# Second mixer's attention: mask and position bias added on Pool ahead of the logits instead of by an identity product

### What does this kernel compute?

```python
def block_fn(args):                      # one block of 128 queries
    ...
    score = jnp.where((key_pos[None, :] <= t[:, None])[None], score, -jnp.inf)
    _, sel = lax.top_k(score, topk)      # topk = 128 keys for each query
    ...
    dist = t[None, :, None] - sel
    bias = jnp.swapaxes(rel_bias[t5_bucket(dist)], -1, -2)
    logits = jnp.einsum('bqhd,bqkd->bqhk', qb, k_sel).astype(jnp.float32) * HEAD_DIM ** -0.5
    logits = logits + bias.astype(jnp.float32)
    logits = jnp.where((dist >= 0)[:, :, None, :], logits, -jnp.inf)
    p = jax.nn.softmax(logits, axis=-1).astype(v.dtype)
    o = jnp.einsum('bqhk,bqkc->bqhc', p, v_sel)
    return jnp.einsum('bqhc,hcd->bqhd', o, w_uv)...
```

### What does the change do?

Pool adds the mask and the bias of a group and writes the sum into the group's buffer of `P_sb`. VectorE's fused add and maximum reads that buffer in place of `T_all`. The identity products are gone, and the q k product starts its bank. Pool prepares groups 0 to 2 first, and then, after the scaling of group n, group n + 3, for which it waits until the transposes of group n have been made.

```diff
@@ -431,6 +431,7 @@
         dots_used = sem("dots_used")
         causal = sem("causal")
         masked = sem("masked")
+        biased = sem("biased")
         x_max = sem("x_max")
         x_inv = sem("x_inv")
         x_prob = sem("x_prob")
@@ -749,10 +750,33 @@
                     pool.wait_ge(x_inv, L * NT + t + 1)
                     scale_rows(xP_sb[L][:, t % 3], soft[:, t % 3, 2, :], XH, M).then_inc(x_prob, 1)
                 if L == 1:
-                    for n, (qb, g) in enumerate(attention_groups()):
+                    gs = attention_groups()
+
+                    def masked_bias(n):
+                        qb, g = gs[n]
+                        w = (qb + 1) * P
+                        if n == 0:
+                            pool.wait_ge(ld["bias"], 16)
+                            pool.wait_ge(causal, 2)
+                        elif n < 3:
+                            wait_filled(pool, f"1.xp.{NT - 1}.1")
+                        else:
+                            pq, pg = gs[n - 3]
+                            wait_filled(pool, f"1.pt.{pq}.{pg}.{pq}")
+                        if g == 0 and qb:
+                            pool.wait_ge(masked, qb)
+                        for h in range(4):
+                            ins = pool.tensor_tensor(P_sb[:, n % 3, h, 0:w], T_all[:, 4 * g + h, S - w:S], masks[qb][:, 0:w], ALU.add)
+                        ins.then_inc(biased, 1)
+
+                    for n in range(3):
+                        masked_bias(n)
+                    for n, (qb, g) in enumerate(gs):
                         pool.wait_ge(l_inv, n + 1)
                         pool.wait_ge(l_exp, 4 * (n + 1))
                         scale_rows(P_sb[:, n % 3], soft[:, n % 3, 2, :], 4, (qb + 1) * P).then_inc(l_prob, 1)
+                        if n + 3 < len(gs):
+                            masked_bias(n + 3)
                 pool.wait_ge(tab_ready, 2 * (L + 1))
                 pool.wait_ge(xn_stored, 16 * NT * (L + 1))
                 N = (NP + 1) * L
@@ -1345,19 +1369,12 @@
                         w = (qb + 1) * P
                         if qb == 0:
                             pe.wait_ge(feat_normed, feats[f"1.q.{2 * g + 1}"])
-                        if g == 0:
-                            if qb == 0:
-                                pe.wait_ge(causal, 2)
-                            else:
-                                pe.wait_ge(masked, qb)
                         bs = [open_bank(f"1.l.{qb}.{g}.{h}") for h in range(4)]
-                        for h in range(4):
-                            pe.matmul(bs[h][:, 0:w], identb[:], masks[qb][:, 0:w], start=True, stop=False)
                         for h in range(4):
                             hh = 4 * g + h
                             r0 = slice((hh % 2) * HD, (hh % 2) * HD + HD)
                             pe.matmul(bs[h][:, 0:w], qT[r0, hh // 2, qb * P:(qb + 1) * P], kT[r0, 0:w],
-                                      start=False, stop=True).then_inc(filled, 1)
+                                      start=True, stop=True).then_inc(filled, 1)
 
                     project("xq.0", C_WI)
                     norm_sum("1.k")
@@ -1844,11 +1861,12 @@
                             wait_filled(dve, f"1.pt.{pq}.{pg}.{pq}")
                         elif n == 1:
                             wait_filled(dve, f"1.xp.{NT - 1}.1")
+                        dve.wait_ge(biased, n + 1)
                         for h in range(4):
                             jn = f"1.l.{qb}.{g}.{h}"
                             wait_filled(dve, jn)
                             dve.tensor_tensor_reduce(out=P_sb[:, n % 3, h, 0:w], in0=bank(jn)[:, 0:w],
-                                                     in1=T_all[:, 4 * g + h, S - w:S], scale=1.0, scalar=-3.0e38,
+                                                     in1=P_sb[:, n % 3, h, 0:w], scale=1.0, scalar=-3.0e38,
                                                      op0=ALU.add, op1=ALU.max, accum_out=soft[:, n % 3, 3, h:h + 1])\
                                .then_inc(emptied["dve"], 1)
                         wait_emptied(dve, f"1.l.{qb}.{g}.3")
```

### What did one profiled run look like?

How to read it: one execution, slowest core, us unless ns; L and a number is a source line. 1 busy time by engine, 2 the same in 40 slices (tenths; PEclk the granted TensorE clock), 3 DMA queues, 4 the chain that set the end, 5 groups by cost and what they waited for, 6 DMA issues and landing times.

```text
span 1491.4 us, 16620 instructions
## 1 busy us (share of the span) xinstructions
PE 1385.7 (93%) x6272; PEld 618.7 (41%) x6337; DVE 590.6 (40%) x1084; ACT 326.6 (22%) x632; POOL 103.0 (7%) x199
## 2 busy tenths in 40 slices
PE   7989998999999999999899978976999999999987
PEld 3445456333333334333454555442333333333333
DVE  5555124133333334233649774132334334332334
ACT  4445111101101101111337664110111111110110
POOL 1001000200000000000000132003000000000000
PEclk9999999999999999999999999987999999999999
DMA  9105365999999999999800020737999999999994
GB/s 315 68 0 198 129 263 203 357 428 426 428 426 425 427 428 428 427 427 419 296 0 1 25 93 1 309 152 275 425 428 427 426 427 426 427 427 427 429 426 203
DMA packets 57332, 457.53 MB, mean 307 GB/s; under 512 B 15516, under 2 KB 22220, under 8 KB 32312
## 3 DMA queue, kind: packets, MB, share of 16 engines
q1 hardware_dynamic: 50928, 447.96, 72.8%
q0 software_dynamic: 5504, 8.68, 1.6%
q10 hardware_dynamic: 840, 0.06, 0.0%
HBM read 459.50 MB, written 10.53 MB: 315 GB/s over the span
## 4 chain that ended last, share of the span: by engine, by line
PE 63%; DMA 23%; DVE 8%; ACT 3%; issue 1%; POOL 0%; SPq 0%; ACTq 0%; DVEq 0%; POOLq 0%
PE ps L1480 20%; PE ps L1155 19%; DMA arena<-in_moe_w_up 14%; PE ps L1494 10%; DMA arena<-in_moe_w_gate 9%; PE ps L1502 6%; PE ps L1473 1%; DVE mix L1774 1%; ACT arena L999 1%; DVE small L1773 1%; DVE arena L1850 1%; DMA mix<-scratch_xn,whole 1%; PE ps L1486 1%; DVE xT L1629 1%; DMA gains<-in_norm_ffn 1%
## 5 line engine op out<-in xcount | busy, mean ns | idle before, releaser
L1480 PE MATMUL ps<-arena,xT 128*64 128x512 f32 x2048 | 461.9, 605 | 26.0 <-DMA arena<-in_moe_w_gate 20.5
L1480 PEld LDWEIGHTS ps<-arena,xT 128*64 128x64 f32 x2048 | 151.6, 139 | 319.2 <-issue 319.2
L2086 DVE TENSOR_TENSOR x<-ps,x 128x1024 f32<-128x1024 f32 x120 | 146.5, 1225 | 219.0 <-PE ps L1502 216.7
L1494 PE MATMUL ps<-arena,xT 128*64 128x512 f32 x1024 | 226.8, 595 | 0.0
L1155 PE MATMUL ps<-xT,arena 128*128 128x512 f32 x384 | 170.6, 599 | 1.8 <-DVE xT L1629 1.4
L1502 PE MATMUL ps<-mix,xT 128*128 128x512 bf16 x660 | 157.4, 379 | 6.4 <-issue 4.8
L1494 PEld LDWEIGHTS ps<-arena,xT 128*64 128x64 f32 x1024 | 70.7, 137 | 131.8 <-issue 127.9
L1155 PE MATMUL ps<-arena,mix 128*128 128x512 f32 (+1 forms) x288 | 119.4, 570 | 0.0
L1502 PEld LDWEIGHTS ps<-mix,xT 128*128 128x128 bf16 x720 | 65.5, 98 | 119.5 <-issue 48.7
L1155 PEld LDWEIGHTS ps<-xT,arena 128*128 128x128 f32 x384 | 72.6, 192 | 92.5 <-issue 89.6
L2069 DVE SCALAR_TENSOR_TENSOR xT<-ps,cur,xT 128x512 f32<-128x512 f32 x32 | 24.0, 751 | 207.3 <-PE ps L1480 207.3
(11 more groups left out here) (268 smaller groups left out, 1110.8 us busy)
## 6 DMA issues: line engine op xcount, KB each, us to landing
arena<-in_moe_w_gate SPq DMA_DIRECT2D x64, 2048.0 KB, 32.3
arena<-in_moe_w_up SPq DMA_DIRECT2D x64, 2048.0 KB, 32.0
arena<-in_moe_w_down SPq DMA_DIRECT2D x64, 2048.0 KB, 34.9
arena<-in_w_out SPq DMA_DIRECT2D x2, 4096.0 KB, 13.5
arena<-in_dsa_w_in SPq DMA_DIRECT2D x1, 5120.0 KB, 16.1
arena<-in_w_mem_kv SPq DMA_DIRECT2D x2, 2048.0 KB, 9.0
scratch_xn<-arena SPq DMA_DIRECT2D x8, 512.0 KB, 2.9
scratch_rep<-scratch_bias SPq DMA_DIRECT2D x1, 3840.0 KB, 17.9
```

The source lines that it names most:

```text
L1480: ins = pe.matmul(ps[e * CAP:(e + 1) * CAP, bank, :], tokT[:, k, e * CAP:(e + 1) * CAP], rows_in[u][:, k, :], start=k == 0, stop=k == KD - 1)
L1494: ins = pe.matmul(ps[e * CAP:(e + 1) * CAP, BANK_Y + c, :], hT[:, j, e * CAP:(e + 1) * CAP], rows_down[u][:, j, c * 512:(c + 1) * 512], st ...
L2086: dve.tensor_tensor(x[:, t, :], ps[:, b:b + 2, :].rearrange("p a n -> p (a n)"), x[:, t, :], ALU.add).then_inc(s_, 1)
```

### How long did it take before?

| | |
|---|---|
| runs of before | 1498.46 us median of 3 (1496.92 to 1500.74) |
| profiled execution | 1493.24 us, its span 1491.4 us |
| PE, DVE, ACT, POOL busy in the span | 93%, 40%, 22%, 7% |
| shares of the chain that ended last | PE 63%, DMA 23%, DVE 8%, ACT 3%, POOL 0% |
| mean granted clock of TensorE | 0.976 of full speed |

### What was predicted before the run?

It called TensorE the pace-setter before, then bounded the changed stage by the ring: 15, 9, 2, 18 to 36 and 8.7 us, together 53 to 70 against 55.2; with a 3 us later start and 2 us clock, 1510 us, 1500 to 1523.

### Faster or slower?

Change in run time: +1.1%.

The changed kernel takes 1514.82 us, median of 4 runs (1512.74 to 1519.27), against 1498.24 us for the kernel before beside it: 16.6 us more, ratio 1.0113, 95% interval 1.0086 to 1.0139. The profiled execution's span is 1510.9 us, against 1491.4.

The account below looks back on a forecast made before the run.

Parts of the forecast that it names:

- Slower, 1510 us, between 1500 and 1523: Whole kernel: slower with chance 0.82, at 1510 us, because the attention stage runs about 10 us longer plus 2 us for clock.
- the sum: Attention stage: scales, transposes, handoffs, additions and tail together 53 to 70 us, against 55.2 us before.
- The identity products hold TensorE for 6 us, and TensorE sets the pace: Attention groups: TensorE, busy 52.94 of 63 us, sets the pace; removing the products can give 6 us at most.
- The additions of groups 4 to 11 take 18 us at a scaling's price, 36 us at two reads: Pool in the ring: bias additions of groups 4 to 11 cost 18 us at scaling price, 36 us at two reads.
- Scales 15 us, transposes 9 us, handoffs 2 us: In the ring: scales 1 to 8 take 15 us, eight transpose sets between 9 us, sixteen handoffs 2 us.
- The tail from the last maximum to the end of the last scale is 8.7 us: End of the attention groups: from the last maximum to the end of the last scale takes 8.7 us.
- Group 1 starts 3 us later: Start of the ring: group 1 begins about 3 us later, behind Pool's biases of groups 1 to 3.
- A lower clock, 2 us: TensorE: being less busy, it may be granted a lower clock, for which 2 us are added.
- The other side, 1495 us if the additions hide in Pool's idle time: Pool: additions at one-operand rate hide in idle time, TensorE regains most of 6 us: 1495 us; chance of faster 0.08.

### Why the forecast of a slower kernel held, and which of its terms were off

**The main cause.** (The attention runs in 12 groups, numbered 0 to 11. The stage, below, is the time from the last cross-attention scaling on Pool to the first product of the output projection: 90.6 us in the trace before, 108.7 us in that of the changed kernel.) The change puts Pool's additions into a ring: Pool scales group n, TensorE transposes it, Pool may then add mask and bias of group n + 3 into the buffer that has come free, and only after that it scales group n + 1. The kernel became 16.6 us slower (1514.82 against 1498.24 us). Two runs show both halves of the cause. With the sums written to buffers of their own, so that Pool no longer waits for the transposes, the kernel was 5.9 us above before instead of 16.6, with the same additions; its stage took 98.4 us. With the ring kept and the additions replaced by one-operand copies that leave the mask out, 12.6 us shorter in all, it was 2.6 us above before; its stage took 92.2 us. So in the ring the additions' length counts about in full (12.6 us shorter, 14.0 us less time), as the line scale, transposes, addition leaves no time to hide it.

**Slower, 1510 us, between 1500 and 1523.** The direction and the mechanism held; 11.5 us were forecast and 16.6 us measured, 18.0 us in the stage of the trace. That the total came no further off is in part luck: the sum lacked 7.4 us at the end of the ring and was 2.8 us short on the waits in it, and gave 1.7 us too many to a late start and 2 us to the clock, which in the trace is a part of those waits. The way from the last scale to the output projection, which the forecast took as unchanged, was 1.4 us shorter (3.9 against 5.3 us).

**The identity products hold TensorE for 6 us, and TensorE sets the pace.** This step did not hold. With the products left out and nothing in their place the kernel took 1496.32 us against 1496.94 us, ratio 0.9997 (0.9986 to 1.0008), so by the medians at most 2.1 us came back; in its one trace the stage was 3.2 us shorter. TensorE's work in the window fell by 4 us, from 52.94 to 48.85 us, and its share of busy time had been read as a bound. The chain of work that ended last in the trace before goes round through all engines: between 863.08 and 925.41 us TensorE has 32% of it, ScalarE's exponentials 30%, VectorE's fused add and maximum 22%, Pool 7%, and the identity products alone 4.3%, or 2.7 us. The sum did not suffer, since it went by the ring and gave the 6 us no place.

**The additions of groups 4 to 11 take 18 us at a scaling's price, 36 us at two reads.** They took 28.2 us, in the middle: four of width 512 took 4.50 us, where four scalings take 2.69 us. The Trainium skill ("GPSIMD Engine Reference", section 3.1) puts an addition of two tensors at the floor of one read port, on which Pool's two read streams take turns, and its 4497 ns for 2048 elements gave an estimate of 1.12 us for 512. The trace agrees with the price, with a mean of 1155 ns; that the port is the reason no run here shows.

**Scales 15 us, transposes 9 us, handoffs 2 us.** Scales 1 to 8 took 15.4 us. Pool's waits for the transposes of groups 1 to 8 add up to 13.8 us, where 11 us were forecast, because TensorE ran part of them at a lower granted clock. Two rows by window of the changed kernel show eight transposes each, of groups 2 and 3, and the start of what follows them; the granted clock is the third number from the end:

```profile
874.00:875.09 1.09, 1.09 (x10) 0.92 (x10) 1.02 (x4) 1.09 (x7) 0.00 (x0) 1.00 0.03 8
879.83:881.80 1.97, 1.97 (x10) 1.64 (x10) 0.00 (x0) 0.60 (x1) 0.00 (x0) 0.50 0.00 0
```

At 1.00 (2.4 GHz) they took 1.09 us, at 0.50 (1.2 GHz) 1.97 us. TensorE had waited 0.78 and 2.53 us for Pool ahead of them, yet the transposes of group 8 ran at 1.00 after a wait of 2.65 us, so the wait just ahead does not by itself tell the clock. By the shorter durations the eight sets would take 9.2 us; they took 12.6 us.

**The tail from the last maximum to the end of the last scale is 8.7 us.** The tail itself was right: 8.7 us, from the start of the last group's maxima on VectorE to the end of the last scale at 941.11.

```profile
932.41 0.69 DVE L1868 CUSTOM_DVE_ANT_0 arena<-ps,arena 128x512 f32<-128x512 f32 x1 [1.02 <-PE ps L1376]
```

What failed is the step ahead of it, the largest miss of the sum: the forecast let the last maximum follow the last addition and put nothing between them. That took 7.4 us, from 925.02 to 932.41. The maximum also needs the last group's logits, which TensorE makes behind the transposes of group 9, and those stand behind the scale of group 9, which Pool does after that addition: 2.69 us of scale, 3.4 us of transposes and 1.3 us until the first logits came first.

**Group 1 starts 3 us later.** It started 1.3 us later, after taking off the 1.6 us by which that trace is late already ahead of the stage.

**A lower clock, 2 us.** The granted clock of the stage did fall, from 0.96 to 0.87, and TensorE waited 23.0 us for Pool in it. The longer transposes of groups 1 to 9 come to an estimated 4.9 us of the stage's 18.0 (3.4 us for groups 1 to 8, and 1.45 us for those of group 9, 3.42 against 1.97 us). No run took them away: with the identity products put back the mean granted clock was 0.92 and the stage 108.8 us, but the transposes of groups 1 to 8 still took 12.7 us. So the clock is a likely part of the loss in the ring, and its price is not shown by a run of its own.

**The other side, 1495 us if the additions hide in Pool's idle time.** Even with the ring taken away they did not hide: 1502.84 us, where the kernel before took 1496.94. Pool then works without a stop from 868.46 to 901.92 and is busy 51 us in a window of 67 us, where it was 23 us in one of 63, and the last groups come late. In that kernel's trace a small VectorE instruction, which turns the sign of the row maxima, was held for 4.95 us until Pool's additions were done. With the sign turned by ScalarE instead, the median was still 1502.32 us, though the one trace, of the fastest run, has a stage of 94.1 us, 4.3 us shorter than with the instruction. So the 5 to 6 us that are left without the ring are not explained: the amount of Pool's work fits the medians, but how they divide between it, the hold-up and the clock was not settled.

### What carries over to other kernels?

Before work moves to an idle engine, write down what its new instruction must wait for and what waits behind it in that engine's order: an engine that is 37% busy (23.20 of 63 us) has no idle time to give if the new work may start only between two steps of the chain. Two ways out were measured here: a buffer of its own, so that the two are no longer tied, gave back 11 of 16.6 us, and a shorter instruction in the same ring, without the mask, 14 us. When you add up such a ring, follow it through its last round; here the sum lacked 7.4 us there. And price what is removed by leaving it out alone; 4 us less work on the busiest engine changed the median by 0.6 us, which is not told from nothing.

### What did the runs show of the hardware?

A VectorE instruction from and to the on-chip buffer can be held for the whole of a run of Pool instructions: with the sums in buffers of their own, one on 128x4 elements took 4.95 us instead of 0.17 us and ended with Pool's four additions. That was the longest; in the changed kernel the same instruction took 0.17 to 0.82 us. Not every small instruction is held: the inverse of 128x4 elements, also from and to that buffer, took 0.17 us at 921.10 in the changed kernel, in the midst of four additions (920.54 to 925.04). Instructions that read the matmul banks kept their length (0.69 us for a copy of 128x512 in all traces). The Trainium skill ("Advanced Engine Details and Errata", section "VectorE Performance Modes") says that VectorE's second port to that buffer is shared with Pool, so that instructions of VectorE that use both ports and Pool's can block each other. The trace agrees in that a hold-up occurs, and adds that one can span four Pool instructions; that the port is the reason no run here shows. Taking the instruction away changed the median by 0.5 us, which the runs do not resolve, and the stage in the two traces by 4.3 us.
